# Two branches of the prompt's attention in one unit of the loop, for the first two query tiles

### What is the reference?

```python
ls = jnp.einsum('bqgrd,bqgkld->bqgrkl', q_rot, k_g).astype(jnp.float32) * scale
ls = jnp.where(smask, ls, NEG)
ps = jax.nn.softmax(ls.reshape(shp[:4] + (-1,)), axis=-1).reshape(shp)
o_sel = jnp.einsum('bqgrkl,bqgkld->bqgrd', ps.astype(v_g.dtype), v_g)
...
lw = jnp.einsum('bqgrd,bkgd->bqgrk', q_rot, kw).astype(jnp.float32) * scale
pw = jax.nn.softmax(jnp.where(wmask, lw, NEG), axis=-1)
o_win = jnp.einsum('bqgrk,bkgd->bqgrd', pw.astype(vw.dtype), vw)
return gates[..., 0:1] * o_cmp + gates[..., 1:2] * o_sel + gates[..., 2:3] * o_win
```

### What was edited?

For query tiles 0 and 1 a unit takes both branches: their keys stand side by side in the bank of their head, with 256 columns for tile 0 and 512 for tile 1. Tiles 2 and 3 keep one branch in a unit. A chunk has 6 units in place of 8. Exponentials and GpSimd's scalings stay one per head and branch; mask, maximum, reciprocal and copies take a whole unit. The small statistics get wider columns.

```diff
-PAIRS = [(c, r, n) for c in range(C) for n in range(PT) for r in range(2)]
-PER_C = 2 * PT
+PAIRS = [(c, rs, n) for c in range(C) for rs, n in [((0, 1), 0), ((0, 1), 1), ((0,), 2), ((1,), 2), ((0,), 3), ((1,), 3)]]
+PER_C = len(PAIRS) // C
+SCALED = [0]
+for _c, _rs, _n in PAIRS:
+    SCALED.append(SCALED[-1] + 2 * len(_rs))
+
+
+def columns_of(i):
+
+    _, rs, n = PAIRS[i]
+    return len(rs) * (n + 1) * P
...
             def p_scores(i):
-                c, r, n = PAIRS[i]
+                c, rs, n = PAIRS[i]
                 if i >= 2:
                     pe.wait_ge(p_exp, i - 1)
+                for at, r in enumerate(rs):
+                    for e in range(2):
+                        part = slice(64 * e, 64 * e + 64)
+                        last = nc.tensor.matmul(ps[:, 2 * (i % 2) + e, at * (n + 1) * P:(at + 1) * (n + 1) * P],
+                                                q_rot[part, c, n * P:(n + 1) * P],
+                                                k_rot[part, 2 * r + c // 4, 0:(n + 1) * P], start=True, stop=True)
+                last.then_inc(p_mm, 1)
+
+            def p_transpose(i):
                 for e in range(2):
...
-                    pe.wait_ge(p_scaled, 2 * i + e + 1)
+                    pe.wait_ge(p_scaled, (SCALED[i] + SCALED[i + 1]) // 2 if e == 0 else SCALED[i + 1])
                     if i >= 1:
                         pe.wait_ge(pt_out[e], i)
-                    for j in range(n + 1):
+                    for j in range(columns_of(i) // P):
...
-                for j in range(n + 1):
+                for k, (r, j) in enumerate((r, j) for r in rs for j in range(n + 1)):
                     for e in range(2):
                         at = 256 * r + 64 * (2 * (c // 4) + e)
                         last = nc.tensor.matmul(ps[64 * e:64 * e + 64, 6 + c % 2, n * P:(n + 1) * P],
-                                                v_tok[:, j, at:at + HD], pt_p[:, i % 2, e, 128 * j:128 * j + 128],
+                                                v_tok[:, j, at:at + HD], pt_p[:, i % 2, e, 128 * k:128 * k + 128],
...
                 for e in range(2):
-                    col = 2 * (i % 4) + e
-                    last = nc.scalar.activation(p_p[:, i % 4, e, 0:(n + 1) * P], ps[:, 2 * (i % 2) + e, 0:(n + 1) * P], ACT.Exp,
-                                                bias=nmax_p[:, col:col + 1], accum_out=sum_p[:, col:col + 1])
+                    for at in range(len(rs)):
+                        keys, col = slice(at * (n + 1) * P, (at + 1) * (n + 1) * P), 4 * (i % 4) + len(rs) * e + at
+                        last = nc.scalar.activation(p_p[:, i % 4, e, keys], ps[:, 2 * (i % 2) + e, keys], ACT.Exp,
+                                                    bias=nmax_p[:, col:col + 1], accum_out=sum_p[:, col:col + 1])
...
-                lo, col = 2 * (i % 2), 2 * (i % 4)
-                s = ps[:, lo:lo + 2, n * P:(n + 1) * P]
-                chain(nc.vector.tensor_tensor(s, s, tab("causal").rearrange("p (o k) -> p o k", o=1).to_broadcast((P, 2, P)),
-                                              ALU.add))
-                nc.vector.tensor_reduce(nmax_p[:, col:col + 2].rearrange("p (e o) -> p e o", o=1), ps[:, lo:lo + 2, 0:(n + 1) * P],
+                lo, col, nr = 2 * (i % 2), 4 * (i % 4), len(rs)
+                s = ps[:, lo:lo + 2, 0:columns_of(i)].rearrange("p e (r k) -> p e r k", r=nr)
+                on_diagonal = s[:, :, :, n * P:(n + 1) * P]
+                mask = tab("causal").rearrange("p (e r k) -> p e r k", e=1, r=1).to_broadcast((P, 2, nr, P))
+                chain(nc.vector.tensor_tensor(on_diagonal, on_diagonal, mask, ALU.add))
+                nc.vector.tensor_reduce(nmax_p[:, col:col + 2 * nr].rearrange("p (e r o) -> p e r o", r=nr, o=1), s,
                                         AX.X, ALU.max, negate=True).then_inc(p_max, 1)
```

More of the change, by code:

```diff
@@ L293, in program @@
         least = kvc_flat[:, 2128:2144]
-        nmax_p = kvc_flat[:, 2144:2152]
-        sum_p = kvc_flat[:, 2152:2160]
-        rec_p = kvc_flat[:, 2160:2168]
+        nmax_p = kvc_flat[:, 2144:2160]
+        sum_p = kvc_flat[:, 2160:2176]
+        rec_p = kvc_flat[:, 2176:2192]
         k_cmp_p = sb("k_cmp_p", [P, 2, 2, NCP])
@@ L620, in _ @@
             nc.gpsimd.memset(qbd, 0.0).then_inc(qbd_zero, 1)
-            for i, (c, r, n) in enumerate(PAIRS):
+            for i, (c, rs, n) in enumerate(PAIRS):
                 pool.wait_ge(p_rec, i + 1)
                 for e in range(2):
[L624 to L627, removed]
+                    for at, r in enumerate(rs):
+                        rows = p_p[:, i % 4, e, at * (n + 1) * P:(at + 1) * (n + 1) * P]
+                        gate, col = 3 * (2 * c + e) + 1 + r, 4 * (i % 4) + len(rs) * e + at
+                        nc.gpsimd.tensor_scalar(rows, rows, rec_p[:, col:col + 1],
+                                                gates[:, n, gate:gate + 1], ALU.mult, ALU.mult).then_inc(p_scaled, 1)
             split_weights(W_OF["out"], len(W_END))
@@ L989, in p_scores @@
             def p_scores(i):
-                c, r, n = PAIRS[i]
+                c, rs, n = PAIRS[i]
                 if i >= 2:
                     pe.wait_ge(p_exp, i - 1)
[L993 to L996, removed]
+                for at, r in enumerate(rs):
+                    for e in range(2):
[3 more added lines that the diff above has]
+                                                k_rot[part, 2 * r + c // 4, 0:(n + 1) * P], start=True, stop=True)
                 last.then_inc(p_mm, 1)
             def p_transpose(i):
-                n = PAIRS[i][2]
                 for e in range(2):
-                    pe.wait_ge(p_scaled, 2 * i + e + 1)
+                    pe.wait_ge(p_scaled, (SCALED[i] + SCALED[i + 1]) // 2 if e == 0 else SCALED[i + 1])
                     if i >= 1:
                         pe.wait_ge(pt_out[e], i)
-                    for j in range(n + 1):
+                    for j in range(columns_of(i) // P):
                         last = nc.tensor.transpose(ps[:, 4 + e, 128 * j:128 * j + 128],
@@ L1365, in p_move @@
                     act.wait_ge(po_mm, i - 1)
-                nc.scalar.activation(pt_p[:, i % 2, 0, 0:(n + 1) * P], ps[:, 4, 0:(n + 1) * P], ACT.Copy).then_inc(pt_out[0], 1)
+                nc.scalar.activation(pt_p[:, i % 2, 0, 0:columns_of(i)], ps[:, 4, 0:columns_of(i)], ACT.Copy).then_inc(pt_out[0], 1)
             def rows_out(c):
@@ L1386, in _ @@
                     attn_hi((i - 5) // PER_C - 1)
-                if i in (32, 40):
+                if i in (4 * PER_C, 5 * PER_C):
                     act.wait_ge(o_mm, NB)
-                    split_weight(W_OF["out"] + (i - 32) // 8)
+                    split_weight(W_OF["out"] + i // PER_C - 4)
             rows_out(C - 1)
@@ L1715, in p_top @@
                     dve.wait_ge(p_exp, i - 3)
-                lo, col = 2 * (i % 2), 2 * (i % 4)
-                s = ps[:, lo:lo + 2, n * P:(n + 1) * P]
-                chain(nc.vector.tensor_tensor(s, s, tab("causal").rearrange("p (o k) -> p o k", o=1).to_broadcast((P, 2, P)),
-                                              ALU.add))
-                nc.vector.tensor_reduce(nmax_p[:, col:col + 2].rearrange("p (e o) -> p e o", o=1), ps[:, lo:lo + 2, 0:(n + 1) * P],
+                lo, col, nr = 2 * (i % 2), 4 * (i % 4), len(rs)
[4 more added lines that the diff above has]
+                nc.vector.tensor_reduce(nmax_p[:, col:col + 2 * nr].rearrange("p (e r o) -> p e r o", r=nr, o=1), s,
                                         AX.X, ALU.max, negate=True).then_inc(p_max, 1)
             def p_sums(i):
-                col = 2 * (i % 4)
+                col, n = 4 * (i % 4), 2 * len(PAIRS[i][1])
                 dve.wait_ge(p_exp, i + 1)
                 if i >= 4:
-                    dve.wait_ge(p_scaled, 2 * (i - 3))
-                nc.vector.reciprocal(rec_p[:, col:col + 2], sum_p[:, col:col + 2]).then_inc(p_rec, 1)
+                    dve.wait_ge(p_scaled, SCALED[i - 3])
+                nc.vector.reciprocal(rec_p[:, col:col + n], sum_p[:, col:col + n]).then_inc(p_rec, 1)
             def p_move(i):
-                n = PAIRS[i][2]
+                w = columns_of(i)
                 dve.wait_ge(pt_mm[1], i + 1)
@@ L1734, in p_move @@
                     dve.wait_ge(po_mm, i - 1)
-                nc.vector.tensor_copy(pt_p[:, i % 2, 1, 0:(n + 1) * P], ps[:, 5, 0:(n + 1) * P]).then_inc(pt_out[1], 1)
+                nc.vector.tensor_copy(pt_p[:, i % 2, 1, 0:w], ps[:, 5, 0:w]).then_inc(pt_out[1], 1)
             N = len(PAIRS)
```

### What does the profiler show before the change?

One profiled execution on the slowest core, in us unless ns is written; L12 is line 12 of the kernel. 1 busy time (PEld: TensorE's weight loads), 2 busy tenths in 40 slices (PEclk: granted clock), 3 DMA queues, 4 the chain that ended last, 5 costly groups with the idle time before them and its releaser, 6 DMA issues.

```text
span 1894.2 us, 31064 instructions
## 1 busy us (share of the span) xinstructions
PE 1723.8 (91%) x13247; PEld 1590.9 (84%) x13247; DVE 762.7 (40%) x1160; ACT 616.7 (33%) x970; POOL 600.7 (32%) x286
## 2 busy tenths in 40 slices
PE   5998989799999999989983666999979999999998
PEld 4997879799999999889983433565979999999978
DVE  5999932520212122460520734777252021212242
ACT  4210145432313132333220333676333231312232
POOL 3551222142333333123312000455413323333311
PEclk9998999899999999989996787999989999999999
DMA  7249611133322222112228184000212222122211
GB/s 238 90 117 140 190 60 75 67 134 134 108 98 85 90 70 87 67 67 80 89 65 263 60 250 135 2 2 2 102 45 78 80 89 90 68 89 90 86 48 73
DMA packets 61276, 180.08 MB, mean 95 GB/s; under 512 B 22851, under 2 KB 23763, under 8 KB 47251
## 3 DMA queue, kind: packets, MB, share of 16 engines
q1 hardware_dynamic: 60466, 177.18, 29.0%
q10 hardware_dynamic: 128, 0.88, 0.3%
q0 software_dynamic: 544, 0.03, 0.0%
HBM read 167.02 MB, written 16.45 MB: 97 GB/s over the span
## 4 chain that ended last, share of the span: by engine, by line
PE 81%; DVE 6%; SPq 4%; DMA 3%; ACT 2%; issue 2%; POOL 1%; ACTq 0%; DVEq 0%
PE ps L651 21%; PE ps L653 21%; PE ps L652 21%; PE ps L752 5%; PE ps L995 2%; PE ps L692 2%; PE ps L1023 2%; PE ps L1006 2%; POOL w_lo L573 1%; SPq L512 1%; SPq L484 1%; SPq L485 1%; DMA attn_t<-in_win 1%; PE ps L914 1%; PE ps L850 1%
## 5 line engine op out<-in xcount | busy, mean ns | idle before, releaser
L573 POOL TENSOR_TENSOR w_lo<-w_raw,w_hi 128x2048 fp32r<-128x2048 f32 x98 | 452.8, 4621 | 891.5 <-ACT w_hi L1063 891.5
L651 PE MATMUL ps<-ha,w_hi 128*128 128x288 f32 x1920 | 574.6, 299 | 32.4 <-DVE hb L1420 15.1
L652 PE MATMUL ps<-hb,w_hi 128*128 128x288 f32 x1920 | 572.0, 298 | 0.0
L653 PE MATMUL ps<-ha,w_lo 128*128 128x288 f32 x1920 | 571.9, 298 | 0.0
L651 PEld LDWEIGHTS ps<-ha,w_hi 128*128 128x128 f32 x1920 | 366.7, 191 | 36.9 <-issue 22.7
L652 PEld LDWEIGHTS ps<-hb,w_hi 128*128 128x128 f32 x1920 | 366.9, 191 | 0.0
L653 PEld LDWEIGHTS ps<-ha,w_lo 128*128 128x128 f32 x1920 | 366.6, 191 | 0.0
L651 PE MATMUL ps<-hid_hi,w_hi 128*128 128x288 f32 x1024 | 301.8, 295 | 0.0
L653 PE MATMUL ps<-hid_hi,w_lo 128*128 128x288 f32 x1024 | 301.6, 295 | 0.0
L652 PE MATMUL ps<-hid_lo,w_hi 128*128 128x288 f32 x1024 | 301.6, 295 | 0.0
L1063 ACT ACTIVATE w_hi<-w_raw 128x2048 fp32r<-128x2048 f32 x98 | 186.9, 1907 | 171.1 <-PE ps L653 165.1
(11 more groups left out here) (247 smaller groups left out, 1999.5 us busy)
## 6 DMA issues: line engine op xcount, KB each, us to landing
w_raw<-in_w SPq DMA_DIRECT2D x98, 1024.0 KB, 4.8
ring<-in_sel_pages SPq DMA_DIRECT2D x64, 256.0 KB, 3.4
ring<-in_cmp_pages SPq DMA_DIRECT2D x40, 256.0 KB, 3.4
attn_t<-in_win SPq DMA_DIRECT2D x16, 512.0 KB, 6.5
cmp_hb<-in_cmp_pages SPq DMA_DIRECT2D x16, 256.0 KB, 2.9
x<-in_x SPq DMA_DIRECT2D x4, 576.0 KB, 5.8
out_y<-x SPq DMA_DIRECT2D x8, 288.0 KB, 2.1
big<-in_cmp_pages SPq DMA_DIRECT2D x8, 256.0 KB, 3.0
```

The costliest lines, as they stand in the source:

```text
L573: nc.gpsimd.tensor_tensor(w_lo[j % 2][:, :], w_raw[:, k, :], w_hi[j % 2][:, :].bitcast(F32), ALU.subtract).then_inc(w_ready, 1)
L651: nc.tensor.matmul(to, wh, chunk(hi, k, a * HT, HT), start=k == 0, stop=False)
L652: nc.tensor.matmul(to, wh, chunk(lo, k, a * HT, HT), start=False, stop=False)
L653: return nc.tensor.matmul(to, wl, chunk(hi, k, a * HT, HT), start=False, stop=k == C - 1)
```

### What were the times without the change?

| | |
|---|---|
| median of 3 runs (lowest to highest) | 1895.42 us (1894.66 to 1896.15) |
| the profiled execution: time, span | 1896.06 us, 1894.2 us |
| mean granted TensorE clock | 0.954 of full speed |
| share of the span busy: PE / DVE / ACT / POOL | 91% / 40% / 33% / 32% |
| the loop of 64 units, about | 1174 to 1330 us |
| PE waits in the loop that the trace shows, sum | 6.0 us |

### Faster or slower?

The kernel now needs 0.7% less time.

The kernel after takes 1880.16 us (median of 8 runs, 1877.9 to 1884.62), the kernel before 1895.04 us (8 runs): a ratio of 0.993, with a 95% interval of 0.9912 to 0.9947. That is 14.9 us by the medians and 10.0 to 16.7 us by the interval.

A forecast was written before the change was run, and what follows sets the result against it. TensorE, busy 19.38 of 20 us in the prompt loop, was taken to set the pace. Spared group boundaries (8.2 us) and shorter waits (perhaps 1 us) were to bring the kernel to 1886.5 us, range 1881.5 to 1892.

The forecast's parts named there:

- TensorE's groups: Prompt loop: each merged unit spares one boundary each of scores, transposes and output products, 0.51 us; 16 units, 8.2 us.
- VectorE's shorter queue: Prompt loop: with fewer, wider VectorE operations, TensorE's short waits on VectorE's copies should shrink by perhaps 1 us in all.
- about 1 us less work per chunk: VectorE in the loop: 16 fewer additions, maxima, reciprocals and copies, each twice as wide, should shed about 1 us per chunk.
- The danger of longer exponentials: Merged units: four exponentials before a bank comes free; if 0.94 us weren't hidden, 16 stalls cost 15 us; slower 0.04.
- its own two terms: Prompt loop: 8.2 us from spared group boundaries on TensorE, and perhaps 1 us from its shorter waits on VectorE's copies.

### Why was the prediction right, and which term it mis-sized?

**Faster, and by TensorE's groups: right.** The main cause of the shorter time is that a merged unit spares TensorE one change each between scores, transposes and output products, at the same instructions. A group here is a run of matmuls of one of these kinds. Where the loop had groups of 0.42, 0.37 and 0.37 us twice, it now has one each of 0.65, 0.59 and 0.59; with the wider tile that is 1.01 us of the 1.74 us by which a chunk's period fell (18.85 to 17.11 us), or 8.1 us over eight chunks. The prediction took 0.15 us for a boundary of transposes or products and 0.21 for one of scores, from groups of different length, and came to 8.2 us. When the merged kernel's transposes and products were dealt out in twelve more groups per chunk, the period rose by 1.80 us, 0.15 for each.

The shapes of the rows bear on the reason: scores are loaded as 64*128, transposes as 128*128, output products as 128*64, so every boundary also changes the shape of what is loaded. The Trainium skill, page "TensorEngine Tiling (Array Packing)", section "Key Properties", says that a change of tiling mode drains TensorE. If these shapes are such modes, the rows agree with a pause at each change, of 0.15 to 0.2 us; no run here changed the kind of matmul without the shape, so the drain itself isn't isolated.

**VectorE's shorter queue: forecast, but its worth on TensorE was mis-sized.** The prediction gave TensorE's waits on VectorE's copies "perhaps 1 us in all". In the kernel before, TensorE lost 0.73 us to waits in each chunk, 0.52 or more of it on VectorE's copy, and in a chunk without a block of weights all of it went: 5.8 us, if all eight chunks are counted like this one. The waits that the profile names (2.8 us on VectorE's copy in the loop) show less than the starts: at the step where a wait of 0.39 us is named, TensorE started 0.52 late, and at another 0.2 late with nothing named. The prediction also gave VectorE about 1 us less work per chunk, and it shed 0.65. With VectorE's mask, maximum, reciprocal and copy made once per branch, in the otherwise merged kernel, the period went from 17.11 to 17.64 us, so 0.53 of the 0.73 us is VectorE's count of operations. In the kernel before, moving one VectorE operation of 0.74 us away from the heavy units took 0.43 us off the period. The last 0.2 us, at ScalarE's copy, wasn't isolated. The Trainium skill, page "VectorE: DVE Perf Modes", section "Rules for kernel authors", advises to minimize the count of chained operations; the trace agrees: 34 to 26 operations over the same elements took VectorE from 14.42 to 13.77 us a chunk.

**The danger of longer exponentials: rightly thought hidden, but ScalarE's queue cost 1.4 us elsewhere.** The way to lose was that four exponentials would hold a PSUM bank too long, and the kernel would take 1902 us. Once the loop's first units are through, no scores wait for a bank, and in the five whole chunks without a block of weights TensorE waits for nothing. In the two where ScalarE also rounds a block of weights, its queue is too long and the period is 17.95 us: these gain 1.05 and not 1.74 us, so 1.4 us of the gain is given back, which wasn't forecast. What TensorE waits for there is ScalarE's copy of transposed rows and not the bank. The chain of waits of the kernel after shows it there, from the exponentials (line 1369) and the block (line 1074) to the copy (line 1377) for which the transposes wait:

```profile
1243.01 1.02 ACT big L1369 x6
...
1244.40 1.24 ACT w_hi L1074
...
1246.07 0.62 ACT pt_p L1377
...
1246.83 1.07 PE ps L1017 x8
```

The sum is then 8.1 + 5.8 - 1.4 = 12.5 us, beside 13.0 us by which the traced loop became shorter and 14.9 us between the medians (10.0 to 16.7 by the interval). It counts eight like chunks, and that it comes so close is in part luck: in the traces six whole chunks, the two with weights among them, take 104.4 us where they took 113.4, which is 9.0 us as the sum has it; the other 4.0 us came at the two ends of the loop, where the units start and run out, and were not taken apart. The predicted time, 1886.5 us, was 6.3 us above the measured 1880.16. The waits make 4.8 us of this, of which the chunks with weights take 1.4 back; the rest lies in what the sum doesn't hold (12.5 of 14.9 us) and in the forecast itself, 8.9 us below the 1895.42 us before, where its own two terms make 9.2. Where the finished chunk's tail (ScalarE's row move and rounding, VectorE's remainder) falls isn't the cause: moved by one iteration in the merged kernel, it left the period at 17.11 us; moved by two in the kernel before, it exchanged VectorE's wait for one of 0.80 us on ScalarE.

### What carries over to other kernels?

When one engine is busy throughout a loop of short groups, fit group times against their length: the part that doesn't shrink is what merging saves. Read lost time from the starts of that engine's groups and not only from the waits that the profile names, as an engine with 76% busy time can still hold it up through the order of its queue. In this kernel longer units left room for VectorE's copies and less for an extra job on ScalarE, so look at the iterations in which such a job stands.

### What wasn't expected of the hardware

The cost of a boundary between transposes and output products was the same 0.15 us at groups of 3 and of 16 instructions, and in either direction, while scores paid about 0.2 us. It shows in the starts alone: in the merged kernel with twelve more groups per chunk, the profile has TensorE busy for all of the 18.92 us. TensorE's instructions themselves took the same time in both kernels: 0.054 us for each of a product's two parts and 0.11 us for a transpose.
